# Gate bias and post scale spread over the tokens by TensorE instead of by broadcast loads

**Trace summary.** The page is one execution under the profiler, slowest core; times in us unless marked ns, Lnnn a source line. Parts: engine busy times, 40 slices in busy tenths (PEclk is TensorE's granted clock), DMA queues, the critical chain, the costliest instruction groups (busy, mean ns, idle before and its releaser), DMA issues.

```text
span 822.1 us, 9995 instructions; the slowest of 8 cores (812.2 to 822.1 us)
## 1 busy us (share of the span) xinstructions
PE 695.8 (85%) x3888; PEld 303.3 (37%) x3888; DVE 434.2 (53%) x1050; ACT 142.2 (17%) x305; POOL 141.3 (17%) x229
## 2 busy tenths in 40 slices
PE   0699888788989999999999999999997477767664
PEld 0466333232434444444455464444443132112111
DVE  4859767522777668746754445486477662000001
ACT  4620021012112122121111211211121120000001
POOL 0000100002132331242040105205123110004100
PEclk9999989898999999999999999999998699999998
DMA  8999999999999999999997769999989999999993
GB/s 245 323 332 330 309 311 332 336 309 313 338 326 329 331 290 316 335 309 312 325 294 239 245 233 269 329 328 287 328 286 281 321 328 345 337 342 340 326 340 121
DMA packets 46275, 252.15 MB, mean 307 GB/s; under 512 B 7948, under 2 KB 10996, under 8 KB 19220
## 3 DMA queue, kind: packets, MB, share of 16 engines
q1 hardware_dynamic: 34992, 231.73, 86.0%
q0 software_dynamic: 7152, 12.99, 5.6%
q10 hardware_dynamic: 4084, 6.79, 2.8%
HBM read 240.08 MB, written 7.21 MB: 301 GB/s over the span
## 4 chain that ended last, share of the span: by engine, by line
PE 61%; DMA 28%; DVE 9%; ACT 1%; issue 1%; SPq 0%; DVEq 0%; ACTq 0%
DMA wslot<-stream 25%; PE acc L578 22%; PE up L527 12%; PE up L528 5%; PE acc L457 3%; PE acc L576 3%; PE states L603 2%; DVE h L1190 2%; PE tapsy L493 2%; DMA xn<-xc 2%; PE tapsy L615 2%; PE states L590 1%; DMA M<-Tl 1%; DVE t L1409 1%; PE turned L665 1%; PE tapsy L631 1%
## 5 line engine op out<-in xcount | busy, mean ns | idle before, releaser
L578 PE MATMUL acc<-wslot,ho 128*64 128x512 f32 x768 | 190.1, 619 | 16.3 <-DMA wslot<-stream 16.3
L527 PE MATMUL up<-h,uslot 128*128 128x512 f32 x224 | 128.2, 655 | 7.8 <-DVE h L1190 7.4
L973 POOL DMA_DIRECT2D M<-Tl x128 | 64.8, 514 | 251.4 <-DVE Tl L1386 238.9
L578 PEld LDWEIGHTS acc<-wslot,ho 128*64 128x64 f32 x768 | 48.2, 139 | 107.9 <-issue 77.9
L1392 DVE TENSOR_TENSOR t<-PH,states 128x768 f32<-128x768 f32 x32 | 29.1, 951 | 105.0 <-PE states L603 104.9
L457 PE MATMUL acc<-wslot,cs 128*2 128x512 f32 x384 | 56.0, 658 | 19.8 <-DMA wslot<-stream 19.8
L527 PEld LDWEIGHTS up<-h,uslot 128*128 128x128 f32 x224 | 35.3, 194 | 91.4 <-issue 89.8
L528 PE MATMUL up<-h,uslot 128*128 128x256 f32 x224 | 68.4, 388 | 0.0
L1465 DVE TENSOR_TENSOR o<-o,gate 128x512 f32<-128x512 f32 x2 | 1.4, 692 | 123.7 <-ACT sq L817 123.7
L528 PEld LDWEIGHTS up<-h,uslot 128*128 128x128 f32 x224 | 43.7, 195 | 55.9 <-issue 55.9
L578 PE MATMUL acc<-wslot,mT 128*64 128x512 f32 x128 | 31.0, 605 | 17.6 <-DMA wslot<-stream 17.6
(11 more groups left out here) (285 smaller groups left out, 885.2 us busy)
## 6 DMA issues: line engine op xcount, KB each, us to landing
wslot<-stream SPq DMA_DIRECT2D x204, 1024.0 KB, 14.6
uslot<-u_stream SPq DMA_DIRECT2D x16, 512.0 KB, 13.1
xn<-xc SPq DMA_DIRECT2D x6, 1024.0 KB, 15.1
M<-Tl POOLq DMA_DIRECT2D x128, 32.0 KB, 6.3
u_dram<-uS ACTq DMA_DIRECT2D x8, 416.0 KB, 8.6
U<-u_dram POOLq DMA_DIRECT2D x64, 52.0 KB, 7.6
tab<-tab_dram ACTq DMA_DIRECT2D x16, 200.0 KB, 7.7
raw<-raw_bc POOLq DMA_DIRECT2D x1, 2048.0 KB, 14.5
```

What stands on the lines that cost most here:

```text
L527: mm(bank[:, 0, :], w, h[:, k, 0:T], start=(k == 0), stop=(k == KD - 1))
L578: last = mm(acc[64 * hh:64 * hh + 64, a % 2, :], xs(k), w[:, kk, hh * 512:hh * 512 + 512], **f)
L973: pool.dma_start(M[H * j:H * j + H, :, :], Tl[:, :, (L - 1 - j) * H:(L - 1 - j) * H + 128]).then_inc(m_in, 16)
```

**Timings so far.**

| | before |
|---|---|
| median of 2 runs | 824.51 us (823.86 to 825.17) |
| profiled execution: its time / span of its slowest core | 823.87 us / 822.1 us |
| spans of the 8 cores | 812.2 to 822.1 us |
| mean granted TensorE clock of a core | 0.951 to 0.969 |
| busy: PE, DVE, ACT, POOL | 85%, 53%, 17%, 17% |
| DMA | 252.15 MB, mean 307 GB/s |
| chain that ended last | PE 61%, DMA 28%, DVE 9%, ACT 1% |

**Computes.**

```python
mod_x = jax.nn.silu(c) @ w_ada[l] + b_ada[l]
sh_x, sc_x, gt_x = jnp.split(mod_x[:, None, :], 3, axis=-1)
...
def _rmsnorm(x, g):
    x32 = x.astype(jnp.float32)
    y = x32 * lax.rsqrt(jnp.mean(x32 * x32, axis=-1, keepdims=True) + RMS_EPS)
    return (y * g.astype(jnp.float32)).astype(x.dtype)
...
    m = g[..., 0, :] * ya + g[..., 1, :] * yb + g[..., 2, :] * yc
    o = m @ w_out
    return s + gate * _rmsnorm(o, g_post)
```

**Modification.** The two rows are loaded early, 2 KB to a partition, into partitions of `rows` that were not used (32j+4 to 32j+7). `lsel`, made by VectorE from the identity, selects those rows. `spread(j)` gets a second matmul that adds the bias in PSUM; `post(j)` is a new step that spreads the post scale through `tn`, and ScalarE copies it to `gall`. The four broadcast loads and the addition on GpSimd are gone; the two loads of `xr` stay.

```diff
+    put(POS["glua"] + 1, "post", 0)
+    put(POS["glua"] + 3, "post", 1)
...
+    lsel = r("lsel", [128, 2, 2, TO])
...
-    ball = r("ball", [128, 2, 512])
...
                 p = slice(64 * half, 64 * half + 64)
                 pair = lambda q: q.rearrange("a (j h c) -> a j h c", j=2, h=2)[:, :, half, :]
-                for dst, src in ((ball, b_ada[0:1, 2 * D:3 * D]), (gall, g_post[0:1, :])):
-                    sp.dma_start(dst[p, :, :], pair(src).to_broadcast([TO, 2, 512])).then_inc(late_in, 16)
                 sp.dma_start(xr[p, :, :], pair(xc[0:TO, :])).then_inc(late_in, 16)
...
+                if u == 8 * NA + NS + 1:
+                    sp.wait_ge(tn_ps, P0_TURNS[("cols", NA - 1)] + 1)
+                    for j in range(2):
+                        for at_, src in ((32 * j + 4, b_ada[0:1, 2 * D + j * UC:2 * D + (j + 1) * UC]),
+                                         (32 * j + 6, g_post[0:1, j * UC:(j + 1) * UC])):
+                            sp.dma_start(rows[at_:at_ + 2, :], src.rearrange("a (r c) -> (a r) c", r=2)).then_inc(post_in, 16)
                 unit(u)
...
+        of_rows = lambda which, j, **f: mm(tn[:, :], lsel[32 * j:32 * j + 32, which, :, :].rearrange("p h t -> p (h t)"),
+                                           rows[32 * j:32 * j + 32, :], **f)
+
         def spread(j):
             turn_bank(EARLY_TURNS + TURN[(j,)])
             pe.wait_ge(acc_out, ACC[f"gate{j}"] + 1)
-            mm(tn[:, :], selg[:, :, :].rearrange("p h t -> p (h t)"), rows[:, :], start=True, stop=True).then_inc(tn_ps, 1)
+            pe.wait_ge(post_in, 64)
+            pe.wait_ge(lsel_done, 1)
+            mm(tn[:, :], selg[:, :, :].rearrange("p h t -> p (h t)"), rows[:, :], start=True, stop=False)
+            of_rows(0, j, start=False, stop=True).then_inc(tn_ps, 1)
+
+        def post(j):
+
+            turn_bank(EARLY_TURNS + TURN[("post", j)])
+            of_rows(1, j, start=True, stop=True).then_inc(tn_ps, 1)
...
-                pool.wait_ge(tn_out, EARLY_TURNS + TURN[(1,)] + 1)
-                pool.wait_ge(late_in, 96)
-                st.link(tt(gate[:, :, :], gate[:, :, :], ball[:, :, :], ALU.add))
+                pool.wait_ge(tn_out, EARLY_TURNS + TURN[("post", 1)] + 1)
                 tt(gate[:, :, :], gate[:, :, :], gall[:, :, :], ALU.mult).then_inc(gate_done, 1)
...
         v.memset(small[:, 60:64], 0.0).then_inc(e_tab, 1)
+        for j in range(2):
+            last = cpy(lsel[32 * j:32 * j + 32, :, :, :].rearrange("p w h t -> p (w h) t"),
+                       ident[32 * j:32 * j + 32, 32 * j + 4:32 * j + 8].unsqueeze(2).to_broadcast([32, 4, TO]))
+        last.then_inc(lsel_done, 1)
         modulate(3)
...
-        dve.wait_ge(late_in, 96)
+        dve.wait_ge(late_in, 32)
```

More of the change, by code:

```diff
@@ L148 @@
         a_ += 2 if step_[1] == "f" else 1
-    if step_[0] in ("turn", "fourier", "spread"):
-        TURN[step_[1:] if step_[0] == "spread" else step_[-1]] = t_
+    if step_[0] in ("turn", "fourier", "spread", "post"):
+        TURN[step_[1:] if step_[0] == "spread" else step_ if step_[0] == "post" else step_[-1]] = t_
         t_ += 1
@@ L355, in program @@
         sem, "s_ps s_rd x_done y_ps y_cp y_rd uo_done yt_done ge_in ge_th ge_done".split())
-    mrg_done, sil_done, prod_done, cy_done, at_done, m_done, gate_done, late_in, sq_done, fold_ps, out_done, out_s, ho_done = map(
-        sem, "mrg_done sil_done prod_done cy_done at_done m_done gate_done late_in sq_done fold_ps out_done out_s ho_done".split())
+    mrg_done, sil_done, prod_done, cy_done, at_done, m_done, gate_done, late_in, sq_done, fold_ps, out_done, out_s, ho_done, post_in, lsel_done = map(
+        sem, "mrg_done sil_done prod_done cy_done at_done m_done gate_done late_in sq_done fold_ps out_done out_s ho_done post_in lsel_done".split())
     block = nc.Block()
@@ L699, in _ @@
                 spread(step[1])
+            elif kind == "post":
+                post(step[1])
         turn_bank(EARLY_TURNS + len(TURN))
@@ L886, in turned @@
                    "fourier": flat(fm[:, :, :]), (0,): gate[:, 0, :], (1,): gate[:, 1, :], "yc": flat(ycT[:, :, :]),
-                   "z": flat(zT[:, :, :]), "m0": flat(mT[:, 0:KW, :]), "m1": flat(mT[:, KW:KD, :])}[what]
+                   ("post", 0): gall[:, 0, :], ("post", 1): gall[:, 1, :], "z": flat(zT[:, :, :]), "m0": flat(mT[:, 0:KW, :]), "m1": flat(mT[:, KW:KD, :])}[what]
             cp(dst, tn[:, :]).then_inc(tn_out, 1)
@@ L920, in _ @@
                 turned(step[1:])
+            elif kind == "post":
+                turned(step)
         act.wait_ge(var_done, 4)
```

**Forecast.** The prediction took TensorE to bound the kernel until about 617 us and the weight stream from 638 us: 824.5 - 4.7 (removed loads) + 1.2 (added matmul) = 821.0 us, 8 in 10 between 816.5 and 825.0.

**After the run.** Change in run time: -0.57%.

| | before | after |
|---|---|---|
| median | 825.33 us (42 runs) | 820.34 us (43 runs) |
| ratio after / before, 95% interval | | 0.9943, 0.9923 to 0.9964 |
| profiled execution: its time / span | 823.87 / 822.1 us | 818.76 / 816.9 us |
| DMA | 252.15 MB | 251.12 MB |
| chain: PE, DMA, DVE | 61%, 28%, 9% | 60%, 27%, 10% |

The kernel became 0.57% faster, 4.7 us of 825 us. The medians are over all runs, while the ratio and its interval leave out the runs of a slower state, in which a die shows a lower granted clock, so 4.7 us is not the difference of the two medians. The slowest core of the profiled execution was core 4 before and is core 2 after; the cores differ by some microseconds in when they reach a unit, so single cores are compared only over stretches.

A forecast was written before the change was run, and what follows sets the result against it.

The forecast's parts named there:

- a full ring: At 605 us, DMA engines busy only 0.61 of the time: weight buffers taken as full, TensorE setting the pace.
- half share: From 630 to 640 us, 3.3 us lost to a slow rate; the broadcast loads were given 1.6 us of it.
- the one near 265 us: First added matmul, where TensorE sets the pace: charged in full, about 1.2 us.
- the other three: Second added matmul and two post steps, in the DMA-bound stretch with TensorE busy 26.8 of 40 us: no cost.
- What was said to cost nothing: GpSimd's addition was off the path; the tiny early loads had 100 us to land: no time charged.
- The wait for `M`: State-space wait before the DMA-bound stretch: might shrink, but only fills the weight buffers; no gain counted.
- strongest rival: Loads only filled DMA time idle during the wait for M; added matmul and selector copies stay: about 826 us, no chance given.

**Why the prediction was right, and where a size was off.**

The change made the kernel faster by 4.7 us: a ratio of 0.9943 (0.9923 to 0.9964) of 825.3 us. The main cause is that four broadcast loads of 256 KB each left the queue of the weight stream just where that stream begins to set the pace. With these four loads alone put back, and everything else kept as changed, the kernel took 825.72 us, 1.0014 (0.9996 to 1.0031) of the kernel before. So the loads cost about 6 us, and the added matmul takes 1 us of the gain back.

**What bounds the kernel.** The prediction said TensorE until about 617 us and the weight stream from 638 us on. That held before, though the DMA share of 0.61 at 605 us, which the prediction read as a full ring, is a single stretch: from 560 to 600 us the share was 0.98. What shows TensorE's pace there is that it was busy for all of these 40 us, and that the units right after it (140 to 149 of 204, each 1 MB of weights) had landed 6 to 15 us before their first matmul. After the change the stream takes the chain over later than was said: on the slowest core a second wait of the state-space part for its tile `M` (9.88 us) and its VectorE work lie on the chain until 676 us. This hid about half of the gain for a while and gave it back once the stream set the pace, since in the meantime the transfers had run ahead: unit 156, near 660 us, landed 6.1 us earlier than before, but its first matmul began only 3.1 us earlier.

**What the loads cost.** The prediction gave them 4.7 us: 3.1 us for 1.05 MB at the stream's 340 GB/s, and 1.6 us, half of the 3.3 us that a slow stretch of the queue (630 to 640 us) had lost; the other half was left to small transfers of the state-space part. This half share is the term that was mis-sized. From a unit just ahead of the loads (148) to the last one (203) the kernel needed 176.9 us with them and 171.1 us without, on the mean of 8 cores: 5.8 us, with a standard error of 1.1. By the packets it is 5.2 us: 512 packets of 2 KB at 0.163 us on 16 engines, which is 2.1 us above the stream's price, not 1.6. The residual's load, of the same form and still there, has another 256 packets at 0.163 us, 2.6 us against 1.5 us at the stream's rate. In the slow stretch itself, on the core that the prediction read, 720 of these 768 packets held the engines for 7.2 us, where their 1.47 MB are 4.3 us at the stream's rate: 2.9 of the 3.3 us. The state-space part's own packets there were 0.18 MB and 7.0% of the engines' 10 us, 0.7 us against 0.5 us at the stream's rate, so little was left for it.

**Why they ran badly.** The prediction took it from the rate only. The runs showed what it is: the transfers were written for 64 partitions at a time. With 2.1 MB in 2 KB packets at the same place, the queue moved 210 GB/s when the packets came from shared rows into 64 partitions, 213 GB/s from distinct addresses into 64 partitions, 285 GB/s from distinct addresses into 128 partitions, and 295 GB/s from shared rows into 128 partitions, always at a full share; weight units in 8 KB packets run at 335 GB/s. So neither the broadcast nor, for the larger part, the 2 KB packet is to blame. Nor is it that a 64-partition transfer here puts two packets into each partition: another load of the kernel does that with 128 partitions, at 0.107 us per packet. From unit 148 to 203 the kernels with 64-partition loads needed 3.5 and 3.1 us more than those with 128-partition loads on the same chip (standard errors 0.7 and 1.0). The whole times agree (1.0063 twice against 1.0040 and 1.0039 of the kernel before), but their intervals overlap. What a 2 KB packet costs by itself is not shown by times: 2.1 MB in 8 KB packets cost these units 8.2 us, no less than the 7.4 us of the same bytes in 2 KB packets into 128 partitions, where the packets' engine time gives 6.2 and 7.5 us. Why the 8 KB loads cost that much stays open.

The Trainium skill, "SBUF — State Buffer", section "Door 1: The DMA port swizzle (why [64,N] ≈ [32,N])", states that a transfer into partitions 0 to 63, or 64 to 127, reaches only 8 of the 16 SBUF ports and is held to about 218 GB/s (196 GB/s measured there for 1 MiB). The 210 and 213 GB/s of the 64-partition transfers here agree with it; no run here shows the ports themselves. By that page's 218 GB/s, 1.05 MB would be an estimate of 4.8 us, which lies beside the 5.2 us of the packets.

**The added matmul.** The prediction charged 1.2 us for the one near 265 us, from two records of 592 ns, and nothing for the other three. On all 8 cores the eight units around it took 33.03 us after and 31.97 us before: 1.06 us. Its two records on the slowest core, 692 and 587 ns, overlap each other by 0.16 us and the next one by 0.07 us, and on the chain they make 1.05 us. That it is charged in full was right: the shift was still there, to 0.1 us, 330 us later. The other added matmul of the gate, near 666 us, shows up on the chain of the slowest core with 1.05 us too, so there it did not lie in a stretch bound by the stream, as was said; but the stream's wait of 15.6 us comes after it, and behind it the gain is 6 us.

**What was said to cost nothing.** GpSimd's addition, the early small loads and the two selector copies on VectorE left no trace in the unit starts. On the slowest core the copies run from 148.5 to 149.1 us, and VectorE then idles for 7.3 us until TensorE's part of the last modulation is there. The wait for `M` did not shrink (10.59 us before and 11.01 us after on the same core), and the prediction had not counted on it.

**The sum.** 824.5 - 4.7 + 1.2 = 821.0 us was forecast; 820.3 us was measured. With the measured terms, and the 825.3 us of the many runs before, it is 825.3 - 5.8 + 1.06 = 820.6 us. That forecast and result lie 0.7 us apart is in part luck: the change itself was forecast at -3.5 us and measured at -4.7 us, and the two runs from which the forecast started lay 0.8 us below the later median.

**The other side.** The strongest rival had been that the loads only filled DMA time that a stalled TensorE left idle. Putting them back showed the opposite: the unit behind them began 7.6 us later, at a full DMA share.

**What to carry to other kernels.**

Loads that stand in the queue of a saturated stream cost it their own engine time, however late their data is used (here more than 100 us later); read their price from the queue's bytes per microsecond at full share in the stretch where their packets pass, not from the rate of the stream. Whether the same broadcast loads would have been free earlier, where TensorE set the pace, was not tried. A row that has to reach all partitions is cheaper loaded once and spread by a matmul while TensorE waits for data anyway; if it must be a broadcast load, give each transfer all 128 partitions (0.125 us per 2 KB packet here, against 0.162). To see what a change moved, compare the starts of the same unit over all cores: a matmul of 1 us and a queue's delay of 6 us are plain there, where the total times need many runs.

**What the runs showed of the hardware that was not expected.**

- Reading one 2 KB piece 128 times from HBM cost hardly more than reading 128 distinct pieces: 0.125 and 0.117 us per packet into 128 partitions, on two chips.
- The number of partitions of a transfer set the packet's time: 0.162 to 0.165 us into 64 partitions, 0.107 to 0.125 us into 128, with the same 2 KB. Two transfers that cover the two halves of the partitions, one behind the other, did not make up for it.
- 2 KB packets into 128 partitions ran at 285 to 295 GB/s, 8 KB packets of the weight stream at 335 GB/s, both at a full share.
- A matmul with only 32 rows of weights (32x128, 512 columns, float32) took as long as one with 128 rows: 587 to 692 against 592 to 697 ns per record.
